# Expert 0's second matrix in idle memory, with the order of the weight ring turned

### What does this kernel compute?

```python
N_EXPERTS, D_EXPERT, TOP_K = 32, 512, 2              # d_model 1024, 512 tokens

def expert_block(args):                              # inside hier_moe
    xb, e = args
    hdn = jax.nn.silu(xb @ w1[e]) * (xb @ w3[e])     # w1[e], w3[e]: 1024 x 512
    return hdn @ w2[e]                               # w2[e]: 512 x 1024
```

### What was edited?

The second matrix of expert 0 leaves the ring and is loaded in two halves of 8 KB per partition: one into the memory of tables that are written from expert 8 on, one into the memory of the first layer's gates (`mods[0][2]`). It is issued behind w1 and w3 of expert 0, ahead of the router's weights, and no longer after the routing lists. The first layer's two gate biases (2 x 512 KB) move from there to the point where w2 of expert 0 has been used, behind w1 of expert 4; the spreading of the gates moves one expert later, and the two context transposes go from experts 4 and 6 to 5 and 6. The ring's later order becomes w1 of e, w2 of e-1, w3 of e, and the places for the loop at the end move with it.

```diff
+    SPARE = 2592
+    spare = base[:, XT * D + CT * D:XT * D + CT * D + 2 * SPARE].rearrange("p (a w) -> p a w", w=SPARE)[:, :, 0:2 * D]
+    once = {("w2", 0): spare, ("w2", 1): view(work, 4096, 2, 2 * D)}
-    asked = [("w1", 0), ("w3", 0), ("w1", 1), ("w3", 1), ("w2", 0), ("w1", 2), ("w3", 2)]
-    for e in range(3, STATIC + 1):
-        asked += [("w1", e), ("w3", e), ("w2", e - 1)]
+    asked = [("w1", 0), ("w3", 0), ("w1", 1), ("w3", 1), ("w3", 2), ("w1", 2), ("w1", 3), ("w3", 3), ("w2", 2)]
+    for e in range(4, STATIC + 1):
+        asked += [("w1", e), ("w2", e - 1), ("w3", e)]
...
-    late_at = dict(w1=(matrix_at[1], used("w1", STATIC - 2)), w3=(matrix_at[2], used("w3", STATIC - 2)), w2=(matrix_at[4], used("w1", STATIC - 1)))
+    late_at = dict(w1=(matrix_at[2], used("w3", STATIC - 2)), w3=(matrix_at[3], used("w1", STATIC - 1)), w2=(matrix_at[4], used("w2", STATIC - 2)))
...
             expert(0, "w1")
             expert(0, "w3")
+            expert(0, "w2")
             sp.dma_start(wr, A["w_router"].rearrange("(k p) n -> p k n", p=P)).then_inc(s["routed_in"], 16)
...
-            for gate, conds, src in gate_of:
+
+            def gates_in(gate, conds, src):
                 for x in conds:
                     sp.dma_start(gate[:, x], src).then_inc(s["gates_in"], 16)
+            gates_in(*gate_of[1])
...
             sp.wait_ge(s["listed"], 2)
-            expert(0, "w2")
-            for e in range(2, STATIC):
-                if e > 2:
-                    expert(e, "w1")
-                expert(e, "w3")
-                if e == 2:
-                    continue
-                expert(e - 1, "w2")
-                if e == 4:
+            expert(2, "w3")
+            for which, e in asked[PLACES:]:
+                if e < STATIC:
+                    expert(e, which)
+                if (which, e) == ("w1", 4):
+                    sp.wait_ge(*used("w2", 0))
+                    gates_in(*gate_of[0])
+                if (which, e) == ("w3", 4):
                     sp.wait_ge(*used("w2", 1))
                     sp.dma_start(side_gain, A["g_ple"]).then_inc(s["side_gain"], 16)
-            expert(STATIC - 1, "w2")
...
-            sp.wait_ge(*used("w2", STATIC - 2))
+            sp.wait_ge(*used("w1", STATIC - 2))
             for z in range(2):
                 sp.dma_start(view(arena, z * SLOT, 4, 512), src_c[:, 4 * z:4 * z + 4, 1536:2048]).then_inc(ring_in[z], 16)
...
                 if e in range(1, 4):
                     turn_mods(e - 1)
-                    spread_gate(2 * e - 2)
-                    spread_gate(2 * e - 1)
-                if e in (4, 6):
-                    t = (e - 4) // 2
+                if e in range(2, 5):
+                    spread_gate(2 * e - 4)
+                    spread_gate(2 * e - 3)
+                if e in (5, 6):
+                    t = e - 5
```

More of the change, by code:

```diff
@@ L788, in first_layer @@
     matrix_at = [view(proj_w, 0, 4096), view(proj_w, 4096, 4096), view(ring, SLOT, 4096), view(ring, 3 * SLOT, 4096), view(proj_w, 8192, 4096), None]
-    once, ONCE = view(work, 4096, 4096), ("w2", 1)
-    asked = [("w1", 0), ("w3", 0), ("w1", 1), ("w3", 1), ("w2", 0), ("w1", 2), ("w3", 2)]
-    for e in range(3, STATIC + 1):
-        asked += [("w1", e), ("w3", e), ("w2", e - 1)]
+    SPARE = 2592
[4 more added lines that the diff above has]
+        asked += [("w1", e), ("w2", e - 1), ("w3", e)]
     use_of = lambda which, e: asked.index((which, e))
@@ L795, in first_layer @@
     used = lambda which, e: (s[dict(w1="h1", w3="h3", w2="y")[which]], e + 1)
-    matrix_in = lambda which, e: (s["once_in"], 16) if (which, e) == ONCE else (s["w"][use_of(which, e) % PLACES], (48 if split(which, e) else 16) * (use_of(which, e) // PLACES + 1))
+    matrix_in = lambda which, e: (s["once_in"], 16 * len(once)) if (which, e) in once else (s["w"][use_of(which, e) % PLACES], (48 if split(which, e) else 16) * (use_of(which, e) // PLACES + 1))
     wide_in = lambda v: v.rearrange("p (k n) -> p k n", n=D_EXPERT)
@@ L810, in first_layer, with blocks_out, blocks_once @@
     first_blocks = lambda which, e: blocks_sixth if split(which, e) else blocks_in(matrix_at[use_of(which, e) % PLACES])
-    second_matrix = lambda e: wide_out(once if ("w2", e) == ONCE else matrix_at[use_of("w2", e) % PLACES])
-    late_at = dict(w1=(matrix_at[1], used("w1", STATIC - 2)), w3=(matrix_at[2], used("w3", STATIC - 2)), w2=(matrix_at[4], used("w1", STATIC - 1)))
-    assert [use_of(*k) % PLACES for k in (("w1", STATIC - 2), ("w3", STATIC - 2), ("w1", STATIC - 1), ("w2", STATIC - 2))] == [1, 2, 4, 0]
+    def blocks_out(v):
+        return lambda f, h: wide_out(v)[:, f, h * 512:(h + 1) * 512]
+    def blocks_once(v):
+        return lambda f, h: v[:, f // 2, f % 2 * D + h * 512:f % 2 * D + (h + 1) * 512]
+    second_blocks = lambda e: blocks_once(once["w2", e]) if ("w2", e) in once else blocks_out(matrix_at[use_of("w2", e) % PLACES])
+    late_at = dict(w1=(matrix_at[2], used("w3", STATIC - 2)), w3=(matrix_at[3], used("w1", STATIC - 1)), w2=(matrix_at[4], used("w2", STATIC - 2)))
+    assert [use_of(*k) % PLACES for k in (("w3", STATIC - 2), ("w1", STATIC - 1), ("w2", STATIC - 2), ("w1", STATIC - 2))] == [2, 3, 4, 0]
     weights = Weights([view(ring, i * SLOT, SLOT) for i in range(SLOTS - 1)] + [view(work, 6144, SLOT)], s["loaded"])
@@ L965, in expert @@
             def expert(e, which):
-                if (which, e) == ONCE:
-                    sp.dma_start(runs(once), A[which][e].rearrange("(a p j) n -> p a (j n)", a=2, p=P)).then_inc(s["once_in"], 16)
+                if (which, e) in once:
+                    sp.dma_start(once[which, e], A[which][e].rearrange("(a p j) n -> p a (j n)", a=2, p=P)).then_inc(s["once_in"], 16)
                     return
@@ L1206, in turn_hidden, with second_product @@
                 return last
-            def second_product(wb):
+            def second_product(block_of):
                 for f in range(FK):
@@ L1211, in second_product @@
                     for h in range(2):
-                        last = pe.matmul(py[h * CAP:(h + 1) * CAP, :], x, wb[:, f, h * 512:(h + 1) * 512], start=(f == 0), stop=(f == FK - 1))
+                        last = pe.matmul(py[h * CAP:(h + 1) * CAP, :], x, block_of(f, h), start=(f == 0), stop=(f == FK - 1))
                 return last
@@ L1229, in second @@
                     pe.wait_ge(s["indexed"], 2)
-                second_product(second_matrix(e)).then_inc(s["y"], 1)
+                second_product(second_blocks(e)).then_inc(s["y"], 1)
             def context_product(i):
@@ L1357, in _ @@
                 pe.wait_ge(d["y_out"], FIRST + i)
-                second_product(wide_out(late_at["w2"][0])).then_inc(d["y"], 1)
+                second_product(blocks_out(late_at["w2"][0])).then_inc(d["y"], 1)
             for z in range(2):
@@ L1902, in _ @@
                     take_mods(e - 1)
-                    add_gate(2 * e - 2)
-                    add_gate(2 * e - 1)
+                if e in range(2, 5):
+                    add_gate(2 * e - 4)
+                    add_gate(2 * e - 3)
                 if e == 3:
```

### Where does the old version spend its time?

One profiled execution on the slowest core, in us unless ns is written; L12 is line 12 of the kernel. 1 busy time (PEld: TensorE's weight loads), 2 busy tenths in 40 slices (PEclk: granted clock), 3 DMA queues, 4 the chain that ended last, 5 costly groups with the idle time before them and its releaser, 6 DMA issues. The chain is left out here.

```text
span 1794.5 us, 24625 instructions
## 1 busy us (share of the span) xinstructions
PE 1740.3 (97%) x9806; PEld 962.4 (54%) x9806; DVE 739.8 (41%) x1583; ACT 551.0 (31%) x1121; POOL 152.5 (8%) x192
## 2 busy tenths in 40 slices
PE   8999988999999999999899999999999999999998
PEld 4443465455555444555474444677645544566663
DVE  2344476132521122333134125577524327466642
ACT  2111487222201112333124112455412233444420
POOL 0310000001111111111000014000000002000000
PEclk9999999999999999999999999999999999999999
DMA  8665687469999999999970222000201012000001
GB/s 286 232 221 187 93 169 112 161 258 403 418 415 415 416 415 418 417 418 419 375 284 18 76 100 88 1 2 1 93 17 36 24 42 93 24 1 2 6 20 47
DMA packets 93057, 324.07 MB, mean 181 GB/s; under 512 B 13048, under 2 KB 29432, under 8 KB 67856
## 3 DMA queue, kind: packets, MB, share of 16 engines
q1 hardware_dynamic: 79088, 302.02, 45.8%
q10 hardware_dynamic: 8656, 12.07, 2.0%
q0 software_dynamic: 5200, 8.41, 1.3%
HBM read 316.53 MB, written 14.06 MB: 184 GB/s over the span
## 5 line engine op out<-in xcount | busy, mean ns | idle before, releaser
L2305 PE MATMUL tail_ps<-arena 128*128 128x512 f32 x488 | 213.3, 592 | 0.0
L1200 PE MATMUL mix_ps<-arena 128*64 128x256 f32 x1568 | 180.1, 382 | 3.3 <-DVE arena L1750 1.7
L1071 PE MATMUL mix_ps<-arena,side 128*128 128x512 f32 x384 | 171.1, 603 | 0.6 <-DMA arena<-in_w_in 0.6
L507 DVE TENSOR_SCALAR_CACHE_REDUCE arena<-tail_ps 128x768 f32<-128x768 f32 x128 | 117.5, 955 | 114.2 <-PE tail_ps L365 69.8
L2305 PEld LDWEIGHTS tail_ps<-arena 128*128 128x128 f32 x488 | 91.8, 190 | 110.3 <-issue 109.9
L1200 PEld LDWEIGHTS mix_ps<-arena 128*64 128x64 f32 x1568 | 110.2, 137 | 70.7 <-issue 18.8
L1212 PE MATMUL mix_ps<-arena 128*64 128x512 f32 x512 | 118.6, 606 | 13.6 <-DMA arena<-in_w 10.4
L1071 PEld LDWEIGHTS mix_ps<-arena,side 128*128 128x128 f32 x384 | 72.7, 193 | 96.8 <-issue 95.0
L2305 PE MATMUL tail_ps<-arena,side 128*128 128x512 f32 (+2 forms) x328 | 123.6, 535 | 0.0
L595 ACT ACTIVATE arena<-arena,tail_small 128x768 f32<-128x768 f32 x128 | 118.0, 926 | 6.4 <-DVE arena L507 6.4
L384 PE MATMUL tail_ps<-first,arena 128*128 128x128 f32 x768 | 97.9, 277 | 0.5 <-ACT arena L595 0.5
(11 more groups left out here) (418 smaller groups left out, 2426.1 us busy)
## 6 DMA issues: line engine op xcount, KB each, us to landing
arena<-in_w SPq DMA_DIRECT2D x81, 2048.0 KB, 17.8
arena<-in_l_w_mod SPq DMA_DIRECT2D x16, 1024.0 KB, 5.9
arena<-in_l_w_in SPq DMA_DIRECT2D x16, 1024.0 KB, 7.1
sixth<-in_w SPq DMA_DIRECT2D x15, 1024.0 KB
sixth<-in_w SPq DMA_DIRECT2D x15, 896.0 KB
arena<-in_w_in SPq DMA_DIRECT2D x12, 1024.0 KB, 9.1
arena<-in_l_w_mod SPq DMA_DIRECT2D x16, 512.0 KB, 6.4
arena<-in_l_w_in ACTq DMA_DIRECT2D x12, 512.0 KB, 10.6
```

Source lines behind the costliest of these rows:

```text
L507: dve.tensor_scalar(self.rows_of(n, x), self.scores_of(n, x), -1.0, None, ALU.mult, ALU.min, accum_out=nm[:, b, x:x + 1]).then_inc(s["maxe ...
L1071: last = pe.matmul(ps[:, u % 4], oT[:, k, t * P:(t + 1) * P], weights.slot(W_IN[n, k // 4], 4, 512)[:, k % 4], start=(k == 0), stop=(k == ...
L1200: last = pe.matmul(out[h * CAP:(h + 1) * CAP, 0:H2], x, block_of(k, h), start=(k == 0), stop=(k == DK - 1))
L2305: last = pe.matmul(out, lhs(k), rhs(k), start=(k == 0), stop=(k == K - 1))
```

### How fast was the old version?

| what | before |
|---|---|
| median of 3 runs | 1796.11 us (1794.81 to 1799.39) |
| the profiled execution | 1796.28 us, span 1794.5 us |
| TensorE busy | 1740.3 us, 97% of the span |
| VectorE / ScalarE / GpSimd busy | 739.8 / 551.0 / 152.5 us |
| DMA packets | 324.07 MB, mean 181 GB/s |
| first product of expert 0 starts | 396.76 us |
| second product of the loop's trip starts | 892.81 us |

### Faster or slower?

The edit hardly moved the run time (+0.22%).

| | before | after |
|---|---|---|
| median of 20 runs each | 1793.85 us (1791.06 to 1799.39) | 1797.30 us (1794.72 to 1801.11) |
| ratio | | 1.0022, 95% interval 1.0014 to 1.0029 |
| profiled execution, and its span | 1796.28 us, 1794.5 us | 1797.74 us, 1796.0 us |
| first product of expert 0 | 396.76 us | 394.42 us |
| first product of the next layer | 914.32 us | 915.59 us |

What follows compares the result with a forecast made beforehand. The prediction took the expert stage as bound by its weight transfers, and set 2.5 us saved against 2 to 4 us of new idle time at the start. It expected no measurable change: 1795.5 us, between 1791.8 and 1799.3.

Steps and rivals of the forecast that it cites:

- The expert stage is bound by its weights: Expert stage, 600 to 800 us: DMA engines always busy at 417 GB/s, so a 2.1 MB matrix costs 5.0 us.
- Net, 2.5 us less must pass: After the load at 393.73 us: 5.0 us of w2 leaves, 2.5 us of gate biases enters; 2 to 4 us new idle.
- From about 441 us both kernels have then loaded the same bytes: Expert stage after the idle time near 426 to 430 us: from about 441 us, equal bytes loaded in both kernels.
- TensorE's order of work hardly matters there: Expert stage: what counts is the bytes left once the stream runs without gaps, and how many gaps it has.
- most of it hidden behind the loop's loads; the next stage's weights set 897.74 us as before: End of experts: one more second product (3.65 us) follows w3 of expert 30, mostly hidden; next stage's weights still set 897.74 us.

### Why was the prediction wrong?

The prediction was 1795.5 us, no measurable change, between 1791.8 and 1799.3 us. The time, 1797.30 us, lies in that range, but the change is measurably slower: 1.0022 of before (1.0014 to 1.0029). That it lies there is in part luck: the forecast was 0.61 us under the 1796.11 us of three runs, and 20 runs put the kernel before at 1793.85 us. Counted from there, the same forecast and range are 1793.2 us and 1789.5 to 1797.0 us.

The expert stretch below is the time from expert 0's first product to the next layer's first product, 517.56 us before and 521.17 us after. A place is one of the six buffers of the weight ring.

- "The expert stage is bound by its weights", so that TensorE's order of work hardly matters: the DMA runs at 416 GB/s from 600 to 800 us, as before, but this held only in part. In the changed kernel TensorE waits for weights from 581 to 685 us and not after that; from 700 to 880 us it is busy for 178.2 of 180 us (177.9 before).
- "Net, 2.5 us less must pass", and this is given back at the start because the stream is held by places: held. In the changed kernel w2 of expert 3 is issued at 425.83 us and w3 of expert 4 right behind it at 426.26 us, and the DMA has lost 2.2 us there, against 2 to 4 us forecast. With the old order of the ring, the matrix still moved and the gates and context done early, the 5 us in which the matrix used to come stayed empty, and the expert stretch was 2.7 us longer than before, about the 2.5 us of the two gate biases. There, a load moved out of a stream that waits for places freed nothing.
- "From about 441 us both kernels have then loaded the same bytes", and no further stop of the transfers until the end: this is the step that failed. The sum has no term for the context transpose that the change moves from expert 4 to 5; it put it at nothing, for the reason that the next point takes up. So it left out the transfers' second hole, 4.7 us at about 494 us. **This hole is the main cause of the loss (1.8 to 2.2 of 3.6 us, by two experiments), and two parts of the change make it together.** The context's scaling, moved into expert 5, waits for TensorE and stands on VectorE ahead of the overflow chain (11 us of small operations, which come before the copy of expert 5's hidden values), so these values come late and TensorE waits 8.44 us instead of 3.24 us. And in the ring's new order, w2 of expert 7, whose place only that late product frees, is issued ahead of w3 of expert 8, whose place is long free. SyncE stood for 19.3 us, and the queue ran dry. With the context move alone undone, the expert stretch was 1.78 us shorter than in the change. In a variant of the changed kernel that had all gates done early, adding the move made the stretch 2.15 us longer, and the time went from 1.0012 to 1.0023 of before. The two intervals of the times overlap; the stretches, one profile each, and the hole in the trace carry the verdict. The same move in the kernel before, with the old ring, gave TensorE the same 8.44 us wait, but the transfers had no gap, the stretch was 0.28 us shorter and the time 1.0008 of before (0.9997 to 1.0020).
- "TensorE's order of work hardly matters there" was the reason behind that omission. In these kernels it was true only while SyncE had loads to issue whose places were free: the load of w3 of expert 8 was issued 0.4 us behind the one that had waited 19.3 us, though its own place had been free since about 481 us. The Trainium skill's page "DMA: Bandwidth & Descriptors", section "Anatomy of one DMA — SWDGE (gpsimd) path", says that DMA engines do not wait on semaphores and that any wait is made by the issuing sequencer before dispatch. The trace agrees for SyncE's loads: SyncE issued no load in those 19.3 us.
- At the end, "most of it hidden behind the loop's loads; the next stage's weights set 897.74 us as before": this failed too. In the changed kernel TensorE runs the loop's two first products without a break and waits for no weights there, and the next stage starts at 899.01 us straight behind the loop's second product. Before, TensorE waited 3.5 us for weights at the end (2.1 us ahead of second products and 1.4 us ahead of a first one) and 1.28 us more ahead of the next stage. So the end is now set by TensorE's own work, which runs late. What the ring's order adds to this was not isolated. With the context back and all gates done early, the stretch was still 1.05 us longer than before; 4.1 us of idle transfers less 2.5 us saved would be enough for that, but no experiment shows that it is the cause.

In sum: 2.5 us of bytes were saved, 2.2 and 4.7 us of transfers lost, and the expert stretch became 3.6 us longer, the time about 3.5 us. The second hole accounts for 1.8 to 2.2 us of this; how the rest comes about (the first hole, the ring's order, the gates) stays open.

### What carries over to other kernels?

Where one engine issues all loads of a ring in one order, a load that waits for its place holds up every load behind it (19.3 us here, while the next load's place was free): order the loads as their places come free, and look at which wait is the last of all. Before a small piece of work is moved on an engine that is far from busy (VectorE is busy for 41% of the span here), look at what stands behind it in that engine's order in just that step. And look whether the next load can be issued in the time that a load taken out of a stream leaves: with the old order of the ring, 4.8 of the 5.0 us stayed empty.

### What was not expected of the hardware?

After the 8.44 us without work, the second product of expert 5 took 6.51 us instead of the 3.65 us of other second products. In the changed kernel's windows the granted clock is 1.00 up to the wait, 0.73 in it and 0.55 over the product, near the lower of the two levels, and 1.00 again from 497 us:

```profile
476.00:481.50 5.50, 5.50 (x48) 3.41 (x44) 4.95 (x17) 0.38 (x1) 0.75 (x1) 1.00 1.03 423
482.00:490.00 8.00, 0.00 (x0) 0.00 (x0) 7.19 (x27) 1.15 (x1) 0.00 (x0) 0.73 1.01 421
490.00:496.50 6.50, 6.41 (x16) 1.91 (x16) 0.92 (x2) 0.00 (x0) 0.00 (x0) 0.55 0.57 228
497.00:504.00 7.00, 7.00 (x62) 5.22 (x62) 2.87 (x3) 0.70 (x2) 2.62 (x2) 1.00 0.91 325
```

So the place came free 2.9 us later than by the wait alone. The kernel before pays this too (5.35 us after 3.24 us of waiting). The length of the wait does not decide how much: with only the context move made in the kernel before, the product took 5.22 us after 8.44 us (granted clock 0.69 over it), and with the context back and all gates done early in the changed kernel, 6.50 us after 3.24 us (0.56):

```profile
482.26 6.50 PE L1223 MATMUL mix_ps<-arena 128*64 128x512 f32 x16 [3.24 <-issue]
```

Why it differs is not shown.
